# A reordering in a float32 decoder trunk: T3's adding transfer is issued ahead of T4's, and ScalarE copies the third partial sum ahead of T4's rounding

### What does this kernel compute?

```python
for layer in range(DEPTH):                                   # DEPTH = 2
    xn = rms_norm(h, norm_mix_g[layer])
    ...                                                      # the mixer of this layer gives mix
    h = h + mix
    hn = rms_norm(h, norm_ffn_g[layer])
    h = h + (jax.nn.silu(hn @ ffn_w_gate[layer]) * (hn @ ffn_w_up[layer])) @ ffn_w_down[layer]
return rms_norm(h, norm_final_g)
```

### What does the change do?

GpSimd issues the transfers of a layer in the order T3, T4 of the first unit, T3 of the second, and from there T3 of the next unit ahead of T4 of the present one; the semaphore of the T3 transfers is split in two, used in turn. ScalarE's unit took B21, B22, T4 and the down slab and then the third copy; now it takes B21 and B22, the third copy, T4, the first SiLU, and then the down slab. VectorE's order within a unit stays as it was. Ahead of the first unit VectorE takes one activation and one low part ahead of T3's low part.

```diff
-        third_added = sem("third_added")
+        third_added = [sem(f"third_added{i}") for i in range(2)]
...
+        def third_sum(l, a):
+
+            n = seven_no(l, a)
+            return third_added[n % 2], 16 * (n // 2) + 16
+
...
-                sum_of_prep[place["t3", l, a]] = (third_added, 16 * seven_no(l, a) + 16)
+                sum_of_prep[place["t3", l, a]] = third_sum(l, a)
...
-                nc.gpsimd.dma_start(raw_of(y), piece(n, 0, SLAB), accum_op=ALU.add).then_inc(third_added, 16)
+                nc.gpsimd.dma_start(raw_of(y), piece(n, 0, SLAB), accum_op=ALU.add)\
+                    .then_inc(third_sum(l, a)[0], 16)
...
                 if (kind, a, b) in (("norm", 1, 1), ("norm", 3, 1)):
-                    for unit in SEVEN_AT[a // 2]:
-                        add_third(a // 2, unit)
-                        add_fourth(a // 2, unit)
+                    l, units = a // 2, SEVEN_AT[a // 2]
+                    add_third(l, units[0])
+                    add_fourth(l, units[0])
+                    add_third(l, units[1])
+                    for unit, following in zip(units[1:], units[2:]):
+                        add_third(l, following)
+                        add_fourth(l, unit)
+                    add_fourth(l, units[-1])
...
                     seven_copy(a, 1)
-                    next_hi(4)
+                    next_hi(2)
                     seven_copy(a, 2)
+                    next_hi()
                     seven_silu(a, 0)
+                    next_hi()
                     if leads:
                         next_hi()
                     seven_silu(a, 1)
...
-                        dve.wait_ge(third_added, 16 * seven_no(l, a) + 16)
+                        dve.wait_ge(*third_sum(l, a))
...
                 block_add(SEVEN_AT[l][0], 0)
-                split_los(f + 6)
                 activate(3, 1)
                 at_lo_evac(2, 0, 0, 1)
+                split_los(f + 6)
                 split_forms()
```

### What did one profiled run look like?

One profiled execution on the slowest core, in us unless ns is written; L12 is line 12 of the kernel. 1 busy time (PEld: TensorE's weight loads), 2 busy tenths in 40 slices (PEclk: granted clock), 3 DMA queues, 4 the chain that ended last, 5 costly groups with the idle time before them and its releaser, 6 DMA issues.

```text
span 558.0 us, 7380 instructions
## 1 busy us (share of the span) xinstructions
PE 548.7 (98%) x2805; PEld 461.0 (83%) x2805; DVE 474.1 (85%) x564; ACT 348.9 (63%) x475; POOL 29.0 (5%) x70
## 2 busy tenths in 40 slices
PE   8999999999999999999999999999999999999996
PEld 7899978887888788888888888888788888878785
DVE  5769996798989999878798998977989898989765
ACT  6877664664767486655666366646576666748524
POOL 1200001100000010000000000001010000000000
PEclk9999999999999999999999999999999999999999
DMA  8995546845979879774469422409789697977102
GB/s 295 409 404 196 189 150 211 270 123 132 298 258 286 307 203 340 189 286 167 151 256 346 174 76 76 151 29 292 284 221 339 187 314 243 295 284 211 56 0 75
DMA packets 32867, 122.42 MB, mean 219 GB/s; under 512 B 3648, under 2 KB 4800, under 8 KB 30784
## 3 DMA queue, kind: packets, MB, share of 16 engines
q1 hardware_dynamic: 30384, 105.04, 49.8%
q0 software_dynamic: 2304, 16.78, 15.7%
q10 hardware_dynamic: 144, 0.14, 0.1%
HBM read 120.89 MB, written 1.05 MB: 219 GB/s over the span
## 4 chain that ended last, share of the span: by engine, by line
PE 71%; DVE 16%; DMA 5%; issue 4%; ACT 3%; POOL 0%; SPq 0%; DVEq 0%; ACTq 0%; POOLq 0%
PE bank L1792 12%; PE bank L1794 12%; PE bank L1793 12%; DVE w_lo L1133 7%; PE bank L2266 5%; PE bank L2265 5%; PE bank L2270 5%; PE bank L1903 4%; PE bank L2237 3%; DMA spare<-in_slabs 2%; DMA sixth_raw<-in_slabs 2%; PE bank L1906 2%; DVE raw L1597 2%; PE bank L2242 1%; ACT w_hi L682 1%
## 5 line engine op out<-in xcount | busy, mean ns | idle before, releaser
L1133 DVE TENSOR_TENSOR w_lo<-raw,w_hi 128x2048 fp32r<-128x2048 f32 (+2 forms) x71 | 156.2, 2211 | 21.5 <-ACT w_hi L682 21.0
L682 ACT ACTIVATE w_hi<-raw 128x2048 fp32r<-128x2048 f32 (+2 forms) x66 | 120.8, 1846 | 5.0 <-DMA raw<-in_slabs 2.8
L1792 PE MATMUL bank<-w_lo,yT_hi 128*128 128x512 f32 (+1 forms) x226 | 91.3, 404 | 2.2 <-DVE yT_lo L1690 1.6
L1794 PE MATMUL bank<-w_hi,yT_lo 128*128 128x512 f32 (+1 forms) x226 | 88.1, 390 | 0.0
L1793 PE MATMUL bank<-w_hi,yT_hi 128*128 128x512 f32 (+1 forms) x226 | 87.8, 389 | 0.0
L1133 DVE TENSOR_TENSOR w_lo<-sixth_raw,w_hi 128x2048 fp32r<-128x2048 f32 x22 | 50.3, 2285 | 5.0 <-ACT w_hi L682 5.0
L1792 PEld LDWEIGHTS bank<-w_lo,yT_hi 128*128 128x128 f32 x226 | 42.5, 188 | 13.1 <-DVE yT_lo L1690 4.2
L2265 PE MATMUL bank<-w_hi,forms_hi 128*128 128x512 f32 x128 | 50.4, 394 | 0.0
L1794 PEld LDWEIGHTS bank<-w_hi,yT_lo 128*128 128x128 f32 x226 | 42.4, 188 | 9.1
L2266 PE MATMUL bank<-w_hi,forms_lo 128*128 128x512 f32 x128 | 49.9, 390 | 0.0
L1793 PEld LDWEIGHTS bank<-w_hi,yT_hi 128*128 128x128 f32 x226 | 42.6, 189 | 7.4
(11 more groups left out here) (289 smaller groups left out, 1136.5 us busy)
## 6 DMA issues: line engine op xcount, KB each, us to landing
raw<-in_slabs SPq DMA_DIRECT2D x146, 512.0 KB, 7.7
sixth_raw<-in_slabs SPq DMA_DIRECT2D x28, 512.0 KB, 7.6
sixth_raw<-in_slabs POOLq DMA_DIRECT2D x6, 1024.0 KB, 11.3
spare<-in_slabs SPq DMA_DIRECT2D x12, 512.0 KB, 4.9
raw<-in_slabs POOLq DMA_DIRECT2D x6, 1024.0 KB, 8.8
spare<-in_slabs POOLq DMA_DIRECT2D x4, 1024.0 KB, 10.4
raw<-in_slabs SPq DMA_DIRECT2D x5, 256.0 KB, 4.6
h<-in_x SPq DMA_DIRECT2D x2, 512.0 KB, 6.7
```

The costliest lines, as they stand in the source:

```text
L682: A(w_of(s, c), raw_of(r, c), ACT.Copy).then_inc(hi_ready, 1)
L1133: V.tensor_tensor(w_of(s, c, 1), raw_of(preps[s][0], c), w_of(s, c).bitcast(F32), ALU.subtract).then_inc(lo_ready, 1)
L1792: T.matmul(o, st_hi, mv_lo, start=first, stop=False, skip_group_check=onto)
L1794: return T.matmul(o, st_lo, mv_hi, start=False, stop=last, skip_group_check=onto)
```

### How fast was the old version?

| | before |
|---|---|
| time, median of 3 runs | 561.09 us (559.78 to 562.26) |
| profiled execution, its own time | 559.87 us |
| its span in the profile | 558.0 us |
| TensorE busy | 548.7 us (98%) |
| VectorE busy | 474.1 us (85%) |
| ScalarE busy | 348.9 us (63%) |
| granted TensorE clock, whole span | 0.999 |
| TensorE busy in 110 to 130 us | 19.66 of 20.00 us |
| TensorE busy in 170 to 200 us | 29.70 of 30.00 us |
| TensorE busy in 200 to 230 us | 30.00 of 30.00 us |
| TensorE busy in 400 to 420 us | 19.66 of 20.00 us |
| TensorE busy in 480 to 510 us | 28.88 of 30.00 us |
| longest single wait of TensorE on VectorE's `yT_lo` | 1.1 us |

### Did it help?

Change in run time: +7.9%.

The changed kernel takes 604.99 us (median of 4 runs, 603.65 to 606.81), against 560.59 us (559.78 to 562.26) for the kernel before in the same runs: a ratio of 1.079, 95% interval 1.0745 to 1.0835. The profiled execution has a span of 604.5 us against 558.0, and a mean granted clock of 0.961 against 0.999.

A forecast was written before the change was run, and what follows sets the result against it. TensorE was taken as the bound in the units, stalled by a longer chain: 6 x 5.1 + 2 x 3.9 = 38 us, less 2 us of closed gaps, +36 us, giving 597 us, range 586 to 608.

The forecast's parts named there:

- The gaps that could close: TensorE's gaps in the units' four stretches, 2.1 us in all: the most an earlier T3 and earlier activation can give back.
- The series in each unit: From T1's end, copy through gate run in series, about 10.2 us; TensorE needs the gate after 6.35 us, stalls 3.9 us.
- The second wait: Behind the first gate, TensorE runs out of T4 work and waits 1.2 us more, except in a layer's last unit.
- the clock was taken as unchanged: Clock was granted in full before; no row shows what 4 us stalls do to it; the range's top leaves room.
- T4's transfer has room: T4's transfer, issued behind T3's, has room, since T4's rounding is later by then.

### Why was the prediction right in direction and path, and 8 us short?

The main cause of the loss is ScalarE's new order in each unit: with that order alone put into the kernel before, it took 609.4 us, with the same eight TensorE waits (29.8 us together) as the whole change.

**The gaps that could close: right.** The forecast allowed 2.1 us, the sum of TensorE's gaps in the stretches of the units. They closed: the changed kernel shows no wait on `yT_lo`, the low part of the transposed gate, and TensorE is busy for 20.00 us of 110 to 130 us where it was for 19.66. With ScalarE's new order alone in the kernel before, only the two gaps of 0.34 us, one in each layer's first unit, stayed, so these two belong to the earlier activation; that an earlier T3 closes the others is not shown, as they were gone there too.

**The series in each unit: right, link by link.** The forecast was that from T1's end the copy, T4's rounding and low part, the first add, the first SiLU, the down slab's rounding and low part and the gate now run one behind the other, 10.2 us, where TensorE has other work for 6.35 us. In the second unit the copy starts at 183.62 and the gate ends at 193.86 us, 10.24 us later. The trace's wait at the first transposes is 3.72 us there. The forecast's 3.9 us was counted from matmul starts; counted so, TensorE takes 10.49 us from T1's end to the first transposes (183.42 to 193.91), 4.1 us more than the 6.35 us before (10.50 us, with the wait filled by added matmuls). With the down slab's rounding taken out of the series, and everything else as changed, the time was 580.0 us against 605.0, and the first wait in that unit 1.34 us; a part of this gain is the clock, which stayed at 0.999. Of the 21 us that stayed, 15.7 us stand in fourteen waits at the transposes: with T4's rounding behind the copy the series still ends after TensorE needs it. T4's share was not tried by itself. One reading was off, without an effect on the sum: before, the down slab's rounding did not end while TensorE was on T1, but ran to 178.38 us, past T1's end at 177.24, and the copy stood behind it.

**The second wait: not seen in the changed kernel, but real at full clock.** The forecast had 1.2 us more in six units at the second transposes. The changed kernel has no such wait. With the first wait filled by 28 added matmuls a unit it is there, 0.85 us in the second unit; from the first transposes to the second, TensorE then takes 3.13 us against 2.08 before, so about 1.05 us in the forecast's terms. A slower TensorE had hidden it: at half clock that way took 3.90 us.

**The step that failed: the clock was taken as unchanged.** The forecast said that no row showed what a 4 us stall does to the clock, and put nothing into the sum for it, only into the range. At each of the eight waits the granted clock fell to 0.50, in six of them within the wait and in two up to 1.2 us behind it, and stayed there for some us of work; its mean was 0.961. Filling the wait brought it to 1.000 and the time to 597.5 us, so the missing term measures 7.5 us net by medians, or 5.4 us by ratios (0.0096 of 558.9 us). That 597.5 us is so near the forecast 597 us is in part luck, as the kernel before took 558.9 us in those runs and 561.1 us in the forecast: the rise was 38.7 us there, where 36 us were forecast, and the first wait, sized 3.9 us in place of 4.1 us in eight units, is about 2 us of that difference. Of the two levels the Trainium skill tells in "TensorE: Matmul & The Clock Gate", Part 1: the clock is halved, from 2.4 to 1.2 GHz, when TensorE has been idle, and sustained work brings it back. The trace agrees: TensorE stood from 152.3 to 156.0 us, the clock was 0.50 from 155 to 161 us, and 1.00 again by 162 us.

**T4's transfer has room: right with ScalarE's new order, and only there.** With the whole change ScalarE takes T4 late and finds it landed (in the second unit, no wait ahead of its rounding at 184.11 us). With ScalarE's old order kept and the transfers' new order, it waited 8.81 us for that transfer in the second unit, and the kernel took 572.4 us. So the transfers' order is no gain by itself, and the forecast had not priced that.

### What carries over to other kernels?

On an engine that works in program order, moving a step behind something that comes late moves all that follows it too; go through the other engines' lists (here VectorE's, left unchanged) for who waits for these followers, and add up the whole series against the work that the bound engine has meanwhile. Each part of a change can lose by itself: here ScalarE's new order alone lost 50.5 us, the rest of the change alone 13.5 us, and both together 44.4 us. So price each part with and without the other. If the sum gives the bound engine repeated waits of some us, look for the granted clock behind them as a term of its own.

### What did the runs show of the hardware?

- All eight waits of TensorE of 3.7 to 3.8 us in the changed kernel brought a clock of 0.50, within the wait or up to 1.2 us behind it, and waits of 6.3 and 5.0 us did too, with ScalarE's old order put back; with the down slab's rounding moved ahead of the first SiLU, the longest wait was 1.3 us and the clock stayed at 0.999. Added matmuls whose result nobody reads paid for themselves here: 224 of them took the kernel from 605.0 to 597.5 us.
- A wait can vanish from the list because the waiting engine has become slower: the wait of 0.85 us at the second transposes shows at a clock of 1.000 and not at 0.50. Eight waits of 29.8 us in all stand beside 46.5 us of longer span; most of the rest is in matmuls that look busy (TensorE busy 567.7 us against 548.7).
- Where GpSimd had two transfers to issue one behind the other, the later one came only about when the earlier had landed. With ScalarE's old order in the changed kernel a transfer landed 8.0 us after its issue, and the next was issued 8.3 us behind it, 7.39 us of that as "issue" (time in which the engine waited for nothing that the profile shows). In the kernel before, 7.2 to 8.9 us of "issue" stand ahead of six T3 transfers. What holds it was not tried by itself.
